# The keys of heads 0 to 6 turned in 32x32 blocks by VectorE instead of by TensorE

### What does this kernel compute?

```python
def hgrn2_chunked(q, k, v, log_f, s0):
    ...
    def step(S, inp):
        qc, kc, vc, gc = inp
        bcum = jnp.cumsum(gc, axis=2)
        rel = jnp.where(mask, bcum[:, :, :, None, :] - bcum[:, :, None, :, :], -jnp.inf)
        A = jnp.einsum('bhtk,bhtsk,bhsk->bhts', qc, jnp.exp(rel), kc)
        o = jnp.einsum('bhts,bhsv->bhtv', A, vc) + jnp.einsum('bhtk,bhkv->bhtv', qc * jnp.exp(bcum), S)
        b_last = bcum[:, :, -1:, :]
        S = jnp.exp(b_last[:, :, 0, :])[..., None] * S + jnp.einsum(
            'bhsk,bhsv->bhkv', kc * jnp.exp(b_last - bcum), vc)
        return S, o
    S, o = lax.scan(step, s0, (to_chunks(q), to_chunks(k), to_chunks(v), to_chunks(log_f)))
    ...
```

### Which lines change?

For heads 0 to 6, TensorE no longer turns the keys. VectorE turns the row of 1,024 tokens in place, in blocks of 32x32; that leaves each block turned, but on its old partitions. Sixteen copies of 32 partitions by 256 columns bring the blocks to their partitions in `r_kt`: the first seven by ScalarE, in step 7, and the other nine by VectorE, in step 8. TensorE waits in step 9 for both. ScalarE's copies out of PSUM go away for these heads. Head 7 stays as it was.

```diff
+KEYS_ACT = 7
...
+        KEY_BLOCKS = [(b, d) for b in range(NQD) for d in range(NQD)]
+
+        def key_block(b, d):
+
+            dst = r_kt[b * BLK:(b + 1) * BLK, 0:NP].rearrange("t (c d e) -> t c d e", c=CK, d=NQD)[:, :, d]
+            return dst, r_K[d * BLK:(d + 1) * BLK, 0:NP].rearrange("t (c b e) -> t c b e", c=CK, b=NQD)[:, :, b]
...
@@ TensorE @@
-                elif s == 8:
-                    pe.wait_ge(VR.sem, VR.at(h, "w64" if final else "u64"))
+                elif s == 8 and final:
+                    pe.wait_ge(VR.sem, VR.at(h, "w64"))
                     for c in range(CK):
                         mm = nc.tensor.transpose(bank[5 + c // 4][:, tokens(c % 4)], r_K[:, tokens(c)], ident[:, :])
                     mm.then_inc(PR.now("kt"), 1)
                 elif s == 9:
                     pe.wait_ge(AR.sem, AR.at(h, "kt"))
                     pe.wait_ge(v_moved, (h + 1) * MOVED)
+                    if not final:
+                        pe.wait_ge(k_moved, h + 1)
...
-                    mm.then_inc(PR.now("u"), 1)
+                    mm.then_inc(*(PR.many("u") if final else PR.many("kt", "u")))
@@ ScalarE, at the end of step 7 @@
+                    if not final:
+                        act.wait_ge(k_turned, h + 1)
+                        for b, d in KEY_BLOCKS[0:KEYS_ACT]:
+                            out, blocks = key_block(b, d)
+                            ins = A(out, blocks, ACT.Copy)
+                        ins.then_inc(AR.now("kt"), 1)
-                elif s == 8:
+                elif s == 8 and final:
                     act.wait_ge(PR.sem, PR.at(h, "kt"))
...
@@ VectorE @@
+                elif s == 8 and not final:
+                    dve.wait_ge(PR.sem, PR.at(h, "L32"))
+                    dve.wait_ge(VR.sem, VR.at(h, "w64"))
+                    V.transpose(r_K[:, 0:NP], r_K[:, 0:NP]).then_inc(k_turned, 1)
+                    dve.wait_ge(k_turned, h + 1)
+                    for b, d in KEY_BLOCKS[KEYS_ACT:]:
+                        ins = V.tensor_copy(*key_block(b, d))
+                    ins.then_inc(k_moved, 1)
```

More of the change, by code:

```diff
@@ L345, in build @@
         smp_gated = sem("sample_output_gated")
+        k_turned, k_moved = sem("keys_turned_in_blocks"), sem("key_blocks_moved")
         pool_one, am_zero = sem("gate_ones"), sem("am_zero")
```

### Where does the old version spend its time?

The page is one execution under the profiler, slowest core; times in us unless marked ns, Lnnn a source line. Parts: engine busy times, 40 slices in busy tenths (PEclk is TensorE's granted clock), DMA queues, the critical chain, the costliest instruction groups (busy, mean ns, idle before and its releaser), DMA issues.

```text
span 1021.9 us, 20503 instructions
## 1 busy us (share of the span) xinstructions
PE 1014.6 (99%) x7867; PEld 965.6 (94%) x7867; DVE 719.4 (70%) x1300; ACT 418.5 (41%) x844; POOL 18.5 (2%) x45
## 2 busy tenths in 40 slices
PE   9999999999999999999999999999999999999998
PEld 8999999999999978889999999999999999997886
DVE  6899677676776925673758959596776959596355
ACT  7444333333333614442343444443443444383222
POOL 1000000000000000000000000000000000000000
PEclk9999999999999999999999999999999999999999
DMA  8003121112111334213224133242423224152064
GB/s 256 22 22 83 43 67 57 41 41 68 55 41 41 124 137 150 104 68 82 58 63 127 31 94 85 64 105 59 126 62 89 57 82 106 62 178 104 30 242 170
DMA packets 134689, 89.26 MB, mean 87 GB/s; under 512 B 38261, under 2 KB 125254, under 8 KB 134646
## 3 DMA queue, kind: packets, MB, share of 16 engines
q1 hardware_dynamic: 112438, 73.39, 24.1%
q10 hardware_dynamic: 22208, 15.27, 4.9%
HBM read 67.86 MB, written 16.59 MB: 83 GB/s over the span
## 4 chain that ended last, share of the span: by engine, by line
PE 93%; DVE 4%; SPq 1%; issue 1%; ACT 1%; DMA 0%; POOL 0%; ACTq 0%; DVEq 0%; POOLq 0%
PE bank L699 33%; PE bank L756 28%; PE bank L844 14%; PE bank L724 4%; PE bank L1102 3%; PE bank L938 2%; PE bank L1051 1%; PE bank L1058 1%; PE bank L1060 1%; SPq L515 1%; PE bank L826 1%; PE bank L1045 1%; PE bank L861 1%; PE bank L963 1%; PE bank L933 1%
## 5 line engine op out<-in xcount | busy, mean ns | idle before, releaser
L699 PE MATMUL bank<-reg_a,wsplit 128*128 128x352 f32 x2304 | 380.0, 324 | 0.5 <-DVE arena L2532 0.5
L699 PEld LDWEIGHTS bank<-reg_a,wsplit 128*128 128x128 f32 x2304 | 368.6, 188 | 2.2 <-DVE arena L2532 0.7
L756 PE MATMUL bank<-reg_a,wsplit 128*128 128x264 f32 x1344 | 165.7, 284 | 0.0
L756 PEld LDWEIGHTS bank<-reg_a,wsplit 128*128 128x128 f32 x1344 | 164.1, 188 | 0.2 <-DVE arena L1956 0.2
L756 PE MATMUL bank<-reg_b,w_ring 128*128 128x264 f32 x1008 | 124.6, 284 | 0.0
L756 PEld LDWEIGHTS bank<-reg_b,w_ring 128*128 128x128 f32 x1008 | 123.3, 188 | 0.0
L844 PE MATMUL bank<-reg_b,reg_a 128*128 128x512 f32 x288 | 69.3, 396 | 0.0
L844 PEld LDWEIGHTS bank<-reg_b,reg_a 128*128 128x128 f32 x288 | 53.7, 188 | 12.7 <-issue 0.4
L1984 DVE TENSOR_TENSOR arena<-arena,bank 128x264 f32<-128x264 f32 x84 | 34.8, 427 | 34.1 <-PE bank L756 33.0
L1323 ACT ACTIVATE arena<-bank 128x264 f32<-128x264 f32 x84 | 32.2, 390 | 54.7 <-PE bank L756 50.0
L1301 ACT ACTIVATE w_ring<-wraw 128x512 fp32r<-128x512 f32 x42 | 26.1, 631 | 68.9 <-PE bank L756 68.9
(11 more groups left out here) (300 smaller groups left out, 1484.1 us busy)
## 6 DMA issues: line engine op xcount, KB each, us to landing
wraw<-in_w_in SPq DMA_DIRECT2D x64, 512.0 KB, 4.1
first_x<-in_x_prompt SPq DMA_DIRECT2D x8, 512.0 KB, 6.9
wraw<-in_w_out SPq DMA_DIRECT2D x8, 512.0 KB, 3.9
w_out_raw<-in_w_out SPq DMA_DIRECT2D x8, 512.0 KB, 5.1
arena<-in_w_out SPq DMA_DIRECT2D x8, 512.0 KB, 5.4
arena<-in_x_prompt SPq DMA_DIRECT2D x8, 512.0 KB, 3.4
x_scratch<-arena SPq DMA_DIRECT2D x8, 512.0 KB, 2.7
arena<-arena SPq DMA_DIRECT2D x128, 32.0 KB, 2.4
```

The lines of the kernel that those rows point to most:

```text
L699: mm = nc.tensor.matmul(bank[b][:, 0:CH], w[wi][:, k, :], rhs[hi], start=(k == 0 and i == 0), stop=(k == KT - 1 and i == 2))
L756: mm = nc.tensor.matmul(bank[banks[q]][:, 0:QT], w[wi][:, k, :], B_OP[name][hi][:, k, q * QT:(q + 1) * QT], start=(start and k == 0 and i ...
```

### How fast was the old version?

| | |
|---|---|
| median of 3 runs | 1023.17 us (1023.01 to 1024.77) |
| the profiled execution's own time | 1024.26 us |
| its span in the profile | 1021.9 us |
| TensorE busy (matrix products) | 1014.6 us, 99% of the span |
| TensorE busy (weight loads, beside the products) | 965.6 us, 94% |
| VectorE busy | 719.4 us, 70% |
| ScalarE busy | 418.5 us, 41% |
| share of TensorE in the chain that ended last | 93% |
| transposes of the keys (L1045) | 64, the first at 529.4 us, the last at 942.3 us |

### What was expected?

The prediction took TensorE to bound the kernel: 1023.17 us less 6.4 us (0.92 us in each of seven heads) gives 1016.8 us, with added VectorE and ScalarE work ending in time; range 1015.5 to 1020.5 us.

### Did it help?

The edit saved 0.52% of the run time.

The changed kernel takes 1018.47 us (median of 6 runs, 1018.03 to 1019.52), the kernel before 1024.07 us beside it (6 runs, 1023.01 to 1024.77). The ratio is 0.9948, with a 95% interval of 0.9938 to 0.9958: 5.6 us less by the medians. The profiled execution of the changed kernel took 1018.07 us, with a span of 1016.1 us instead of 1021.9.

A forecast was written before the change was run, and what follows sets the result against it.

The forecast's parts named there:

- a head gives back 0.92 us: TensorE's queue in one head: removing eight transposes frees the 0.92 us between their weight loads and the next projection group's.
- The new work fits into VectorE's idle gap: VectorE, idle 7.98 us from 586.63: turn 1.24 us, nine copies about 2.9, ending near 590.8, before TensorE wants the keys.
- the slack: Hand-over of keys to TensorE: VectorE ends near 590.8, ScalarE near 590.7, TensorE wants them at 591.45; some 0.6 us spare.
- The way to the other side: Strided 32-row copies take twice as long, keys come at 593.4, TensorE stands 2 us per head: 1031 us; slower: 0.07.
- Sum: 1023.17 - 6.4 = 1016.8 us.: Whole kernel: the earlier time of 1023.17 us less 6.4 us for seven heads gives 1016.8 us.
- the term of the heads: Heads 0 to 6: 0.92 us off TensorE's queue in each, 6.4 us in all.
- the last step: From TensorE's queue to the kernel's end: a microsecond taken out is a microsecond off the end, unless TensorE then waits.

### Why was the prediction right, and where its size was off?

The main cause: TensorE bounds this stage, and the change takes eight transposes out of its queue in each of seven heads. The way from the last level products (keys with queries inside a chunk, one projection group ahead of the transposes) to the state products (which read the turned keys) fell from 9.6 to 8.7 us in every head, 6.2 us in all. With eight idle transposes put back on TensorE and everything else left as changed, the way was 9.6 us again and the time 1025.49 us, no better than the kernel before (1023.58 us beside it): the gain is queue time on TensorE, and neither the dropped eviction from PSUM nor the shorter chain adds to it.

- *"a head gives back 0.92 us"*. Right: 0.89 us per head. It was read from the start of the transposes' weight loads to the start of the next group's. The busy time of a single transpose would have misled: a record lasts 273 ns, but eight of them hold the queue for 0.92 us, 115 ns each. The Trainium skill ("TensorE: Matmul & The Clock Gate", Part 4: PE-mode transpose) gives about 275 ns for a transpose of this size in a kernel, for bf16, and the fp32 records here are as long (273 ns); back to back it is not what a transpose costs.
- *The new work fits into VectorE's idle gap.* Right. The turn took 1.25 us and nine copies 2.69 us, of 0.287 us each (0.29 to 0.35 forecast). A ScalarE copy took 0.416 us where a 64x256 copy out of PSUM, at 0.385, had been the measure, so seven took 2.99 us and not 2.7. They still ended 0.67 us before TensorE came; the forecast had said 0.6, with VectorE as the last to end, and it was ScalarE, 0.3 us behind VectorE: two errors nearly cancelled, so the slack came out right in part by luck. With fourteen of the sixteen copies left out, the state products came no earlier.
- *The way to the other side, keys that come late.* It did not happen, but the mechanism is real, and near: with twelve copies on ScalarE and four on VectorE, TensorE waited in all seven heads, up to 1.5 us each, and the kernel took 1028.73 us.
- *"Sum: 1023.17 - 6.4 = 1016.8 us."* The way was right, the size of the gain a little too large: 5.6 us by the medians instead of 6.4. Of the 1.7 us between 1016.8 and 1018.47, 0.9 is the start of the sum: the kernel before has a median of 1023.17 us over three runs and of 1024.07 over six. The other 0.8 lies in the term of the heads, 6.2 us and not 6.4, and above all in the last step, that what TensorE gives back arrives whole at the end. In the two profiled executions the last stores are issued 6.8 us earlier (1019.29 and 1012.49): 6.2 us from the heads, and 0.6 from small waits of TensorE that happened to be shorter. Then about 1.0 us was lost at the very end: the program ends 3.6 us after the stores begin and not 2.6. There the last packets of the stores start only when the fetch of a packet of instructions ends, and the last of the 64 parts in which the stores report their landing comes 0.9 us after the first 62. With six copies on ScalarE and ten on VectorE that fetch came only after the stores had landed, the loss was gone and the time was 1017.01 us, beside 1018.85 with seven. What places the fetch was not found. Small waits of TensorE in the heads, up to about 1 us in one head, come and go in every kernel, the one before included, and blur the rest.

The Trainium skill ("VectorE: DVE Perf Modes", Rules for kernel authors) sends a 128x128 transpose to TensorE where a result in PSUM is acceptable, and says that VectorE turns 32x32 blocks only (The three transpose paths). The trace agrees on the second: one turn of 1.25 us needed sixteen copies to finish the job. On the first the measurement decides otherwise here: TensorE needs 0.92 us and VectorE and ScalarE together 6.7 us of busy time (the turn and the sixteen copies of a head), and the kernel is still faster, because their work ends before TensorE needs it and TensorE bounds the kernel.

### What carries over to other kernels?

Where one engine is on the chain for 93% of the span, price a step by the time that its neighbours in that engine's queue move apart, and pay with engines that idle there, even several times as much. Then check the hand-over by three ends: when the giver is free, when it ends, when the taker now arrives (earlier than before); past the point where these meet, nearly all of the lateness counts, once per head. And look at the end of both traces: a change in the middle can move something as far away as the last store.

### What was not expected of the hardware?

A ScalarE copy of 32 partitions by 256 columns within SBUF took 416 ns, one of 64 by 256 out of PSUM 381 in the mean: half the partitions did not make it cheaper (the source differs too, so the two are not told apart).

In each of the three traces with seven copies in ScalarE's step 7, the fetch of 8 KB of instructions (307 to 319 ns) falls on the last stores of the program. The stores' last packets began only as it ended, the last part of their landing came 0.8 to 0.9 us after the first 62 of 64, and the span ended 0.9 to 1.0 us later. With one, six and twelve copies no fetch fell there and the loss was absent, so one copy more or less in the middle of the program can decide it.
